# Late modulation sums, one head's routing, one tile's normalisation and the final normalisation placed elsewhere in a two-layer kernel

## The diff under test

In layer 0, the sum of the eighth late chunk moves to units 0 and 1 of the gathers, with a place of its own for the sum; the last Fourier output product follows the fifth directly; the second head's choice keeps only its first part ahead of unit 0, the rest is made inside unit 0; the gathers wait for seven spread chunks; the query weights of heads 4 to 6 are loaded after the moved sums. At the change of layers, latent tile 2 is normalised and transposed in unit 44 of layer 0, a third weight chunk is loaded ahead (during unit 47), the 24 steps begin with three of tile 2, and the 64 operations of the late sums are dealt out over 22 steps, behind each step's rotation, where they were 16 half chunks of four ahead of 16 rotations. At the end, each tile's final normalisation and store moves into the second unit of the next tile, the last tile's follows directly in the same block, and the former block of its own (`last_norm`) is removed.

```diff
@@ -185,6 +179,8 @@
         return at((F_LATE_W_AT if i == 0 else LATE_W1_AT) + 2048 * (q % 2), KD // 2, 512)
 
     def late_acc(i, j, s):
+        if i == 0 and j == LATE - 1:
+            return at(HNEXT_AT + 512 * s, 512)
         return at((F_LATE_ACC_AT + 1024 * (j % 2) if i == 0 else LATE_A1_AT + 512 * (j % 2)) + 512 * s, 512)
 
     def late_ones(i):
...
         for q in range(first, end):
             chunk = (w_mod0 if i == 0 else w_late1)[(EARLY if i == 0 else 0) + q // 2]
             wait(eng, n + "used", q - 1)
+            if i == 1 and q == 1:
+                eng.wait_ge(sem("p_mm"), N_FIRST + 2)
             eng.dma_start(at((F_LATE_W_AT if i == 0 else LATE_W1_AT) + 2048 * (q % 2), 2048),
                           chunk[:, q % 2 * 2048:q % 2 * 2048 + 2048]).then_inc(sem(n + f"w{q % 2}"), 16)
             if i == 1 and q == 1:
...
             last.then_inc(sem(n + "sum"), 1)
+
+    def late_share(s):
+
+        return 64 * max(0, min(s - 1, 22)) // 22
+
+    def late_ready(j):
+
+        return min(s for s in range(len(STEPS)) if late_share(s) >= 8 * (j + 1))
+
+    def late_steps(dve, s):
+        for n in range(late_share(s - 1), late_share(s)):
+            j, k, q = n // KD, n % KD, n // 4
+            w, a, c = late_weights(1, q)[:, k % 4, :], late_acc(1, j, 0), silu_c[:, k, 0:1]
+            if k % 4 == 0:
+                dve.wait_ge(sem(f"m1_late_w{q % 2}"), 16 * (q // 2 + 1))
+            if k == 0:
+                wait(dve, "m1_late_spread", j - 1)
+                last = nc.vector.tensor_scalar(a, w, c, None, ALU.mult)
+            else:
+                last = nc.vector.scalar_tensor_tensor(out=a, in0=w, scalar=c, in1=a, op0=ALU.mult, op1=ALU.add)
+            if k % 4 == 3:
+                last.then_inc(sem("m1_late_used"), 1)
+            last = dve.drain()
+            if k == KD - 1:
+                last.then_inc(sem("m1_late_sum"), 1)
 
     def late_spread(pe, i, j):
         n = f"m{i}_late_"
...
-             + [(c, t) for c in range(12) for t in ORDER[4:]])
+             + [(0, 2), (1, 2), (2, 2), (0, 3), (1, 3), (2, 3)] + [(c, t) for c in range(3, 12) for t in ORDER[4:]])
     N_FIRST = 40
     PRODUCTS = 8
...
             sp.dma_start(m_weights(c), w_early1[c]).then_inc(sem(f"m1_w{c}"), 16)
-        for load in range(14):
+        for load in range(15):
+            if load == 14:
+                sp.wait_ge(sem("p_mm"), N_FIRST)
+                sp.dma_start(at(A_W2_AT, 2048), diff_w_in[2]).then_inc(sem("a_w2"), 16)
+                continue
             if load < 2:
                 sp.wait_ge(sem("m1_product"), 7 if load == 0 else 4)
             else:
...
     def step_product(pe, i):
         c, t = STEPS[i]
-        if i == 0 or i == N_FIRST:
-            pe.wait_ge(sem("a_tr_out"), 4 if i == 0 else 6)
+        if i in (0, N_FIRST, N_FIRST + 3):
+            pe.wait_ge(sem("a_tr_out"), {0: 4, N_FIRST: 5, N_FIRST + 3: 6}[i])
         if i < N_FIRST or c < 2:
             load = c + (0 if i < N_FIRST else 12)
             pe.wait_ge(sem(f"a_w{load % 2}"), 16 * (load // 2 + 1))
             w = a_weights(load)
+        elif c == 2:
+            pe.wait_ge(sem("a_w2"), 16)
+            w = at(A_W2_AT, 2048)
         else:
-            pe.wait_ge(sem(f"a_rw{c % 2}"), 16 * (c // 2))
+            pe.wait_ge(sem(f"a_rw{c % 2}"), 16 * ((c - 1) // 2))
             w = a_ring_weights(c)
         w = w.rearrange("p (k n) -> p k n", n=256)
         wait(pe, "p_read", i - 1)
...
                 pe.wait_ge(sem("m1_cols_read"), 1)
             wait(pe, "a_tr_out", i)
             token_turn(pe, i, xn_first, xn_ps)
+        if u == LATER and j == 10:
+            pe.wait_ge(sem("p_turn_out"), turned(N_FIRST))
+            token_turn(pe, 4, xn_first, xn_ps)
         if u >= SIDE + 3 and j in PLACES_PE:
             i = 3 * (u - SIDE - 3) + PLACES_PE.index(j)
             if i < N_FIRST:
...
             if i == 0:
                 act.wait_ge(sem("a_coef"), 1)
             token_out(act, i, FIRST[i], xn_ps)
+        if u == LATER and b == 2:
+            act.wait_ge(sem("e0_x_out"), 5)
+            token_square(act, 2, xn_first)
+            token_roots(act, 2, 3)
+        if u == LATER and b == 6:
+            token_out(act, 4, 2, xn_ps)
         if u >= SIDE + 3 and b in PLACES:
             i = 3 * (u - SIDE - 3) + PLACES.index(b)
             if 1 <= i <= N_FIRST and STEPS[i - 1][0] < 8:
...
                 dve.drain()
             wait(dve, "a_tr", i)
             token_scale(dve, FIRST[i], xn_first)
+        if u == LATER and b == 4:
+            dve.wait_ge(sem("a_rms"), 2)
+            nc.vector.reciprocal(rstd[:, 2:3], rstd[:, 2:3])
+            dve.drain()
+            token_scale(dve, 2, xn_first)
         if u >= SIDE + 3 and b in PLACES:
             i = 3 * (u - SIDE - 3) + PLACES.index(b)
             if i == 0:
...
     def attention_sp(sp):
+        for c in range(3, 12):
+            if c >= 5:
+                sp.wait_ge(sem(f"a_rw{c % 2}"), 16 * ((c - 3) // 2))
+            if c >= 9:
+                sp.wait_ge(sem("p_mm"), N_FIRST + 2 * (c - 5))
+            sp.dma_start(a_ring_weights(c), diff_w_in[c]).then_inc(sem(f"a_rw{c % 2}"), 16)
         sp.dma_start(lam_in, diff_lam.to_broadcast([P, 256])).then_inc(sem("lam_in"), 16)
         sp.dma_start(subg, diff_g.rearrange("a p -> p a")).then_inc(sem("lam_in"), 16)
-        for c in range(2, 12):
-            if c >= 4:
-                sp.wait_ge(sem(f"a_rw{c % 2}"), 16 * (c // 2 - 1))
-            if c >= 8:
-                sp.wait_ge(sem("p_mm"), N_FIRST + 2 * (c - 5))
-            sp.dma_start(a_ring_weights(c), diff_w_in[c]).then_inc(sem(f"a_rw{c % 2}"), 16)
         sp.dma_start(at(A_WO2_AT, 2 * D), diff_w_out[:, 6 * D:8 * D]).then_inc(sem("wo_in"), 16)
         sp.wait_ge(sem("t_mix"), HEADS)
         sp.dma_start(at(A_WO_AT, 6 * D), diff_w_out[:, 0:6 * D]).then_inc(sem("wo_in"), 16)
 
     def attention_pe(pe):
-        for t in (2, 3):
-            token_turn(pe, t + 2, xn_last(t), xn_last_ps(t))
         for i in range(N_FIRST, len(STEPS)):
             step_product(pe, i)
+            if i == N_FIRST + 1:
+                token_turn(pe, 5, xn_last, xn_last_ps)
             if i > N_FIRST and STEPS[i - 1][0] < 8:
                 step_turn(pe, i - 1)
-            j = (i - N_FIRST - 4) // 2
-            if i % 2 == 0 and 0 <= j < LATE:
-                late_spread(pe, 1, j)
+            for j in range(LATE):
+                if late_ready(j) + 1 == i - N_FIRST:
+                    late_spread(pe, 1, j)
+        late_spread(pe, 1, LATE - 1)
 
         def scores(i, c):
 
...
 
     def attention_act(act):
-        for t in (2, 3):
-            token_square(act, t, xn_last(t))
-        token_roots(act, 2, LT)
-        for t in (2, 3):
-            token_out(act, t + 2, t, xn_last_ps(t))
+        token_square(act, 3, xn_last)
+        token_roots(act, 3, LT)
         for i in range(N_FIRST, len(STEPS)):
+            if i == N_FIRST + 1:
+                token_out(act, 5, 3, xn_last_ps)
             if STEPS[i][0] < 8:
                 step_place(act, i)
 
...
 
     def attention_dve(dve):
         nc.vector.memset(late_ones(1), 1.0)
-        dve.wait_ge(sem("a_rms"), 2)
-        nc.vector.reciprocal(rstd[:, 2:LT], rstd[:, 2:LT])
+        dve.wait_ge(sem("a_rms"), 3)
+        nc.vector.reciprocal(rstd[:, 3:LT], rstd[:, 3:LT])
         dve.drain()
-        for t in (2, 3):
-            token_scale(dve, t, xn_last(t))
+        token_scale(dve, 3, xn_last)
         for i in range(N_FIRST, len(STEPS)):
             s = i - N_FIRST
-            if 2 <= s < 2 + 2 * LATE:
-                late_sum(dve, 1, s - 2)
-            if s % 2 and 0 <= (s - 5) // 2 < LATE:
-                late_out(dve, 1, (s - 5) // 2)
             step_rotate(dve, i)
+            late_steps(dve, s)
+            for j in range(LATE):
+                if late_ready(j) + 1 == s:
+                    late_out(dve, 1, j)
+        late_out(dve, 1, LATE - 1)
 
         dve.wait_ge(sem("lam_in"), 32)
         dve.wait_ge(sem("a_tr"), 6)
...
                 act.wait_ge(sem("t_done" if layer else "f_done"), 1)
+            if t == 1 and layer == 0:
+                act.wait_ge(sem("m0_late_spread"), LATE)
             nc.scalar.activation(at(PHT_AT, D) if t == 0 else h_of(t), X[:, order[t], :], ACT.Square, accum_out=s1)
             act.drain()
             nc.scalar.activation(r1, s1, ACT.Sqrt, scale=1.0 / D, bias=eps).then_inc(S("rms"), 1)
...
 
-        NORM_ACT = {2: 1, 10: 2, 17: 3, 21: 4, 25: 5} if layer == 0 else {2: 1, 10: 2, 18: 3}
+        def y_of(t):
+
+            return at((4096, 5120, 7168, 11264)[t], D)
+
+        def last_act(act, t):
+            W(act, "x_out", t + 1)
+            nc.scalar.activation(y_of(t), X[:, t, :], ACT.Square, accum_out=ssq[:, t:t + 1])
+            act.drain()
+            nc.scalar.activation(rstd[:, t:t + 1], ssq[:, t:t + 1], ACT.Sqrt, scale=1.0 / D, bias=eps
```

(73 more changed lines are left out.)

## What the kernel has to compute

```python
for i in range(DEPTH):
    mod_l = (jax.nn.silu(c) @ w_mod[i] + b_mod[i])[:, None, :]
    ...
    sh1_l, sc1_l, ga1_l, sh2_l, sc2_l, ga2_l = jnp.split(mod_l, 6, axis=-1)
    hl = modulate(rmsnorm(xl, norm_g[i, 0]), sh1_l, sc1_l)
    ...
    xl = xl + ga1_l * yl
    hl = modulate(rmsnorm(xl, norm_g[i, 1]), sh2_l, sc2_l)
    ...
    xl = xl + ga2_l * peer_ffn(hl.reshape(B * L, D), peer_wq[i], peer_keys[i], peer_u[i], peer_v[i]).reshape(B, L, D)
return rmsnorm(xl, final_g)

def peer_ffn(h, w_q, keys, u, v):
    q = (h @ w_q).reshape(T, PEER_HEADS, 2, PEER_KEY_DIM // 2)
    s = jnp.einsum('thcd,hcnd->thcn', q, keys).astype(jnp.float32)
    sv, si = lax.top_k(s, PEER_TOPK)
    ...
        act = jax.nn.gelu(jnp.einsum('tkd,td->tk', u[eb], hb), approximate=False)
        return jnp.einsum('tk,tkd->td', (gb * act).astype(hb.dtype), v[eb])
```

## Baseline

| quantity | value |
|---|---|
| median of three runs | 3955.36 us (3949.71 to 3957.34) |
| profiled execution, own time | 3956.19 us |
| its span in the trace | 3954.4 us |
| TensorE busy | 3435.8 us (87%) |
| VectorE busy | 2695.0 us (68%) |
| ScalarE busy | 1640.5 us (41%) |
| mean DMA rate | 370 GB/s |
| gathers | 1280, 1375.82 MB, 84.7% of 16 DMA engines' span |

### One profiled run, no edit

The page is one execution under the profiler, slowest core; times in us unless marked ns, Lnnn a source line. Parts: engine busy times, 40 slices in busy tenths (PEclk is TensorE's granted clock), DMA queues, the critical chain, the costliest instruction groups (busy, mean ns, idle before and its releaser), DMA issues. The chain is left out here.

```text
span 3954.4 us, 36793 instructions
## 1 busy us (share of the span) xinstructions
PE 3435.8 (87%) x9512; PEld 1672.6 (42%) x9512; DVE 2695.0 (68%) x6302; ACT 1640.5 (41%) x4790; POOL 1457.1 (37%) x1321
## 2 busy tenths in 40 slices
PE   8978888888998989999999789888888888888886
PEld 4433433334444443445545464343334333333332
DVE  5867776768998887555554477547767767767765
ACT  3024444445555544533333305414444444444443
POOL 0034444434444434444444200024444444444442
PEclk9999999999999999999999998899999999999999
DMA  7389999999999999999999850159999999999997
GB/s 305 138 347 419 419 419 410 420 420 393 418 404 391 416 419 415 405 420 419 420 419 420 349 191 1 75 208 420 419 420 413 419 416 415 403 420 417 415 410 323
DMA packets 202627, 1462.16 MB, mean 370 GB/s; under 512 B 23088, under 2 KB 23472, under 8 KB 27056
## 3 DMA queue, kind: packets, MB, share of 16 engines
q0 software_dynamic: 189648, 1375.82, 84.7%
q1 hardware_dynamic: 12768, 84.00, 5.4%
HBM read 1457.63 MB, written 2.10 MB: 369 GB/s over the span
## 5 line engine op out<-in xcount | busy, mean ns | idle before, releaser
L1292 PE MATMUL ps<-arena 128*128 128x512 f32 x5120 | 2427.8, 613 | 423.5 <-ACT arena L1333 420.6
L1439 POOL DMA_INDIRECT arena<-experts,arena x1280 | 1437.1, 1123 | 2050.5 <-PE ps L1292 1782.6
L1364 DVE CUSTOM_DVE_ANT_0 arena<-arena 128x1024 f32<-128x1024 f32 x1280 | 1560.0, 1225 | 884.9 <-DMA arena<-experts,arena 877.3
L1292 PEld LDWEIGHTS ps<-arena 128*128 128x128 f32 x5120 | 929.0, 192 | 1744.9 <-ACT arena L1333 884.2
L1325 ACT ACTIVATE arena<-arena 128x1 f32<-128x1 f32 x1280 | 258.4, 202 | 1565.0 <-DVE arena L1364 1553.8
L1333 ACT ACTIVATE arena<-arena 128x128 f32<-128x128 f32 x1280 | 514.2, 402 | 93.0 <-issue 4.6
L1329 ACT ACTIVATE arena<-arena 128x1 f32<-128x1 f32 x1280 | 377.4, 295 | 90.0 <-issue 2.4
L1115 PE MATMUL ps<-arena 128*128 128x256 f32 x1280 | 289.6, 379 | 2.2 <-ACT arena L1261 2.2
L1115 PEld LDWEIGHTS ps<-arena 128*128 128x128 f32 x1280 | 241.9, 190 | 61.8 <-issue 30.2
L665 PE MATMUL ps<-arena 128*128 128x256 f32 x1024 | 234.6, 384 | 4.1 <-ACT arena L647 4.1
L665 PEld LDWEIGHTS ps<-arena 128*128 128x128 f32 x1024 | 197.1, 193 | 53.7 <-issue 24.6
(11 more groups left out here) (172 smaller groups left out, 2003.5 us busy)
## 6 DMA issues: line engine op xcount, KB each, us to landing
arena<-diff_w_in SPq DMA_DIRECT2D x24, 1024.0 KB, 9.1
arena<-experts,arena POOLq DMA_INDIRECT x1280
arena<-w_mod SPq DMA_DIRECT2D x16, 1024.0 KB, 4.9
arena<-w_late POOLq DMA_DIRECT2D x16, 1024.0 KB, 5.7
arena<-peer_wq SPq DMA_DIRECT2D x12, 1024.0 KB, 9.0
arena<-w_mod SPq DMA_DIRECT2D x4, 2048.0 KB, 17.9
arena<-w_early SPq DMA_DIRECT2D x8, 1024.0 KB, 9.5
arena<-b_mod POOLq DMA_DIRECT2D x12, 512.0 KB, 10.5
```

The costliest lines, as they stand in the source:

```text
L1292: last = nc.tensor.matmul(acc(t)[:, half * 512:(half + 1) * 512], diag[:, n % DIAGS, :], ring[:, n % SLOTS, D + half * 512:D + (half + 1) ...
L1364: nc.vector.tensor_tensor_reduce(out=u_row, in0=u_row, in1=h_of(t), scale=1.0, scalar=0.0, op0=ALU.mult, op1=ALU.add, accum_out=dots[:, j: ...
L1439: nc.gpsimd.indirect_dma_start(out=ring[:, n % SLOTS, :], out_offset=None, in_=experts, in_offset=bass.IndirectOffsetOnAxis(ap=idx_sb[:, u ...
```

## A guess before measuring

The gathers were taken to bind over most of the span, DMA engines full at 419 GB/s, about 2.5 us a megabyte. Net gains of 5.4, 11.5 and 2 us sum to 19: 3936 us, between 3922 and 3948.

## Timing with the edit

Run time stayed within half a per cent, down by 0.48%.

| | before | after |
|---|---|---|
| median | 3955.88 us (3949.71 to 3957.91, 6 runs) | 3938.43 us (3930.57 to 3942.21, 6 runs) |
| ratio, 95% interval | | 0.9952 (0.9940 to 0.9964) |
| span in the trace | 3954.4 us | 3936.8 us |

What follows compares the result with a forecast made beforehand.

Steps and rivals of the forecast that it cites:

- Start of layer 0: Gathers wait for the last Fourier product: issued 12.9 us earlier, 7.5 us back for three megabytes of query weights, net 5.4.
- Change of layers: Between layer 0's gathers and layer 1's attention: gain about 14 us, less 2.5 for the chunk loaded in unit 47: 11.5.
- The entry: TensorE's wait from 2240.39 to 2253.25 for two normalised tiles: those 12.9 us can hold products, less about 2 us.
- The failed step: In the 24 projection steps, dealt-out sums leave TensorE the limit at about 4.4 us a step, ending near 2346.
- the 5 us for the last spread and addition: Behind the 24 projection steps, which end near 2346, the last spread and addition add 5 us.
- an old end at 2366: Estimated end of the projection stretch in the kernel before, from twelve steps in 57.9 us, 4.8 each.
- the 2 us allowed for the tile still to be transposed: At layer 1's projection, about 2 us taken off the 12.9 us of TensorE's wait that can now hold products.
- End: Final normalisation after layer 1: 7 us fall away, less 5 for 2 MB of stores and gain vector joining the gathers; net 2.
- The other side: In the gathers, ring stalls of some 3 us per tile and a delayed query lose the 19: about 3960 us; slower, chance 0.04.

## Afterwards

### Why the sum of the prediction held, and one term of it did not

The main cause of the gain: three stretches in which the DMA engines were not full became shorter, by 13.3 us at the start, 12.7 us at the entry into layer 1's projection and 8.0 us at the end, and 18.6 us of that came back in three places, 8.5 us in layer 0's gathers, 6.2 us in the projection steps and 3.9 us in layer 1's gathers. The 2.2 us left to the 17.6 of the traces are attention at a slightly higher granted clock (0.90 against 0.89). Nothing shows them to be the change's doing: attention took between 239.3 and 246.4 us in the traces of kernels that do the same there.

The terms of the forecast add up to 18.9 us and the traces show 17.6, but that is in part luck: the change of layers brought 7.5 us less than forecast, and the other terms together 6.2 us more (start 0.4, layer 0's gathers 1.5, end 1.0, layer 1's gathers 1.1, attention 2.2).

**Start of layer 0** (predicted: 12.9 us won, 7.5 us given back for three moved loads, and 2.5 us more for a fourth one at the change of layers). The first gather was issued 13.3 us earlier, and layer 0's gathers took 8.5 us longer where the four megabytes were priced at 10. That the bytes are enough to explain it was tested: with three further megabytes loaded beside these gathers, and nothing computed on them, the stretch grew by 9.3 us again, 3.1 us a megabyte. VectorE's moved sums do make gathers wait for single slots of the ring (7.1 us at 256.72 and 7.9 us at 299.77, one behind each of the two moved half chunks), but the DMA share stayed at 1.01 or more in the 10 us around each, so the engines had other transfers to work on. The start by itself, and the sums by themselves, were not run on the kernel before.

**Change of layers** (predicted: a gain of 14 us, because with the sums dealt out TensorE would set the pace at 4.4 us a step). This is the term that was mis-sized: it measured 6.5 us. The entry came as forecast, 15.86 us down to 3.17. The steps behind it did not: they took 120.6 us from the first product to the first score, where the forecast amounts to 111 us (2240 to 2351) and the kernel before took 114.4. The failed step is that TensorE, not the late weights, would set the pace: a step took 4.8 us on average instead of 4.4, while the 5 us for the last spread and addition held (5.1). VectorE waited 15.8 us for late weights (4.2 us before), and with 14 of the 16 loads left out the same steps and spread took 105.9 us, at 4.2 us a step. TensorE and VectorE could keep the forecast pace; the weights could not. The forecast's own arithmetic is loose as well: an old end at 2366 and a new one at 2351 make 15 us and not about 14, and the 2 us allowed for the tile still to be transposed stand in neither end.

The first of the long waits shows how (times are those of the changed kernel's trace). The load asked for at 2256.29 landed only for VectorE's operation at 2269.03, 12.7 us later, where the quickest took 5.2; from 2235.76 to 2268 the DMA engines ran at a share of 0.98 and 387 GB/s, with six projection chunks, four late loads and five tables of 0.5 MB each. The tables go through the late loads' own queue, were asked for ahead of this load (2245.44 to 2247.52), and the last of them landed at about 2266.5. From 2262 to 2268 that queue held 98.2% of the engines' time and the projection chunks' queue 4.3%: at its end this load followed the tables of its own queue, and the chunks had slowed both before. The Trainium skill, page "DMA: Bandwidth & Descriptors", section "Queues, rings and completion order", says that each DMA engine takes turns between the queues that have work for it, a packet at a time. The trace agrees as far as it goes: from 2240 to 2256, with work on both, the chunks' queue held 56.7% of the engines' time and the late loads' 43.0%, and the chunks asked for then took 8.6 to 10.0 us to land, where one asked for at 2269.38 took 4.9. Starting TensorE 12.7 us earlier did not start the loads so much earlier: they begin with the block, which came only 4.8 us sooner. But the order of the loads is not all: with three of the projection chunks and the output weights asked for later, 12.0 us of waits stayed, and the time did not move (ratio 0.9958 against 0.9952). How much of the rest is owed to the tables, which were moved in no run, and how much to the two buffers, each of which is held for about 5 us of dealt out work before its next load may be asked for (2286.93 to 2292.08), stays open; a third buffer was not tried.

The two parts at this change need each other, which the forecast did not see. From layer 0's last product to the first score it took 130.3 us before, 129.2 in the changed kernel with the sums put back as half chunks (the early tile without the dealing), 128.6 with the dealing alone on the kernel before, and 123.8 with both (121.6 in a second trace of that code). The early tile alone only lets TensorE reach its wait for VectorE sooner; dealing alone spreads VectorE's work, but the 15.9 us of normalisation stay in front.

**End** (predicted: 7 us won, 5 us given back by 2 MB that join the gathers). 8.0 us fell away and layer 1's gathers took 3.9 us longer; with this part alone on the kernel before it was 7.9 and 5.8, and the times show no difference (ratio 0.9996, 0.9986 to 1.0006). So half to three quarters of what the end gained was paid for by the bytes that joined a full stretch: 2.1 us are left in one pair of traces, 4.1 in the other.

**The other side** (feared: stalls of the ring once per tile and a late query). Neither shows: both gather stretches keep their DMA share of 0.99 to 1.00 and their rate of 412 and 410 GB/s, and their growth is of the size of their added bytes.

### What to carry to other kernels

Price a load that moves into a stretch whose DMA share is 1.00 at its bytes, here 2.0 to 3.1 us a megabyte, before counting what its old place gains. Before an engine is forecast to set the pace of a stretch, follow every stream that it is fed by at the new pace: a start made earlier helps only as far as the loads start earlier too. And where two parts of a change shorten different waits of one stretch, test them apart and together: here each alone brought 1.1 and 1.7 us, both 6.5.

### What the runs showed of the hardware that was not expected

Attention, with the same instructions, took from 239.3 to 246.4 us, in step with TensorE's mean granted clock (0.91 to 0.88), in eight traces of kernels that differ only elsewhere. The windows of it in the kernel with the end alone and in that with the dealing alone:

```profile
2367.97:2607.22 239.25, 214.87 (x695) 100.06 (x696) 146.29 (x230) 102.56 (x220) 1.05 (x3) 0.91 0.08 31
```
```profile
2369.58:2616.01 246.43, 222.66 (x695) 103.57 (x696) 146.40 (x230) 102.50 (x220) 1.05 (x3) 0.88 0.08 30
```

That is 7 us without any change there, as much as the change of layers won; so gains of a few us were read from the stretches in the traces and not from whole times.
